# A hybrid attention, convolution and MoE step: x split once and kept in DRAM, GLU rows regrouped through DRAM, and a new order of TensorE work in the attention stage

### Which function is being tuned?

```python
z = rms_norm(x, g_mix) @ w_in                       # x: 1024 prompt rows and 64 sample rows, 1024 wide
q, k, v, a, b = split(z)                            # q 512, k 128, v 128, a 512, b 512 columns
q, k = rms_norm(q, g_q), rms_norm(k, g_k)           # over heads of 64
u = a * sigmoid(b)                                  # GLU
o = band_attention(q, k, v, ...)                    # windows of 128 past rows, 8 heads, softmax sinks
c = causal_depthwise(u, w_dw, b_dw)                 # 31 taps along the rows
c = silu(layer_norm(c)) @ w_pw + b_pw
x = x + concat(rms_norm(o, g_oa), rms_norm(c, g_oc)) @ w_out
x = x + moe(rms_norm(x, g_ffn))                     # 32 experts, top 2 of the best group
y = x + sigmoid(rms_norm(x, g_ple) @ w_ple_gate) * (p @ w_ple_proj)
```

### What was edited?

- In the GLU stage x is now read in natural order, and raw: the gain `g_mix` goes into the weights when they are split (`gained_parts`, `gained_lo`), and the rows' 1/rms goes into the evictions behind the products. `g_ple` is handled in the same way in the last stage, where `x2_norm` falls away.
- The parts of each tile (1 MB, high and low) are stored to DRAM (`keep_parts`), and the attention stage loads them (`load_parts`) into the buffer that its matmuls read. Its x loads, norms, transposes and evictions are gone.
- GLU rows of a tile are stored to DRAM and read back by phase, eight rows to a partition (`glu_by_phase`). The convolution's groups of 16 channels are now strided by 32: its transposes read, and its evictions write, every 32nd column.
- The last quad of convolution groups runs behind the q, k, v products of tile 0, and the first pair of q, k, v row blocks of tile t+2 ahead of the products with v of tile t.
- The first weight chunks wait for the gains: two small loads, one transpose, one eviction.

```diff
@@ -438,25 +445,44 @@
             buffer, signal, count = chunk_buffer(j)
             eng.wait_ge(signal, 16 * count)
             region_free(eng, j)
-            nc.scalar.activation(chunk_view(j, 0), buffer, ACT.Copy).then_inc(s_whi, 1)
+            hi = chunk_view(j, 0)
+            for at, k in gained_parts(j):
+                last = nc.scalar.activation(hi[at], buffer[at], ACT.Copy, scale=1.0 if k is None else gains[:, k:k + 1])
+            last.then_inc(s_whi, 1)
...
+        def gained_lo(out, hi, full, k):
+            return nc.vector.scalar_tensor_tensor(out, full, gains[:, k:k + 1], hi.bitcast(F32), ALU.mult, ALU.subtract)
+
+        def gained_parts(j):
+
+            whole = slice(None)
+            if j < 4:
+                return [((whole, i), 2 * j + i) for i in range(2)]
+            if j in J_QKV:
+                k, h = 2 * J_QKV.index(j), C // 2
+                return [((whole, 0), k), ((whole, 1, slice(0, h)), k), ((whole, 1, slice(h, C)), k + 1), ((whole, 2), k + 1)]
+            return [((whole,), None)]
+
         def mixer_lo(eng, which, signal, j):
             eng.wait_ge(s_whi, lo_count(j))
-            lo_part(which, chunk_view(j, 1), chunk_view(j, 0), chunk_buffer(j)[0]).then_inc(signal, 1)
+            hi, lo, full = chunk_view(j, 0), chunk_view(j, 1), chunk_buffer(j)[0]
+            for at, k in gained_parts(j):
+                last = lo_part(which, lo[at], hi[at], full[at]) if k is None else gained_lo(lo[at], hi[at], full[at], k)
+            last.then_inc(signal, 1)
...
@@ -470,11 +496,17 @@
         def x_source(t):
             return a["x_prompt"][0, t * P:(t + 1) * P, :] if t < TS else a["x_sample"][0]
 
-        def x_phase(t):
-
-            if t == TS:
-                return a["x_sample"][0]
-            return a["x_prompt"][0].rearrange("(p s) d -> s p d", s=PH)[PH - 1 - t]
+        def x_parts(n):
+
+            return ahl[:, n % 2, :, :].bitcast(F32)
+
+        def parts_out(eng, n):
+
+            eng.wait_ge(s_xo[n % 2], 16 * (n // 2 + 1))
...
@@ -533,12 +565,36 @@
         def _(sp):
             def load_x(n):
                 t = n % NT
-                if n >= 2:
-                    if n < 20:
-                        sp.wait_ge(s_xt, 2 * n - 2)
-                    else:
-                        sp.wait_ge(s_x1, n - 19)
-                sp.dma_start(xb[n % 2][0:rows_of(t), :], x_phase(t) if n < NT else x_source(t)).then_inc(s_x[n % 2], 16)
+                if 2 <= n < NT:
+                    sp.wait_ge(s_xt, 2 * n - 2)
+                    sp.wait_ge(s_ss, n - 1)
+                elif n in (2 * NT, 2 * NT + 1):
+                    sp.wait_ge(s_xt, 2 * NT)
+                elif n > 2 * NT:
+                    sp.wait_ge(s_x1, n - 19)
+                sp.dma_start(xb[n % 2][0:rows_of(t), :], x_source(t)).then_inc(s_x[n % 2], 16)
+
+            def keep_parts(n):
+                sp.wait_ge(s_xl, 2 * n + 2)
+                sp.dma_start(XD[n], x_parts(n)).then_inc(s_xo[n % 2], 16)
+
+            def load_parts(t):
+                if t == 0:
+                    sp.wait_ge(s_z, TS)
+                    sp.wait_ge(s_xo[1], 16 * 4)
+                if t == 1:
+                    sp.wait_ge(s_z, NT)
+                    sp.wait_ge(s_xo[0], 16 * 5)
+                if t >= 2:
+                    sp.wait_ge(s_z, NT + t - 1)
+                sp.dma_start(x_parts(NT + t), XD[t]).then_inc(s_x[(NT + t) % 2], 16)
+
+            def glu_by_phase(t):
+                sp.wait_ge(s_u, t + 1)
+                sp.dma_start(UD[t * P:(t + 1) * P], u_tile[t % 2]).then_inc(s_uo, 16)
+                sp.wait_ge(s_uo, 16 * (t + 1))
+                n = P // PH
+                sp.dma_start(u_all[t * n:(t + 1) * n], UD[t * P:(t + 1) * P].rearrange("(p s) c -> p s c", s=PH)).then_inc(s_ui, 16)
...
@@ -567,7 +623,8 @@
                     sp.dma_start(buffer, source).then_inc(signal, 16)
 
             load_x(0)
-            sp.dma_start(gmix, a["g_mix"][0].partition_broadcast(P)).then_inc(s_gm, 16)
...
@@ -581,10 +638,19 @@
             for row, name in enumerate(("b_dw", "g_cn", "b_cn")):
                 sp.dma_start(taps_in[TAPS + row:TAPS + row + 1, :], a[name]).then_inc(s_st, 16)
             sp.dma_start(vb[:, 3, :], a["cache_v"][0, 0].rearrange("t g d -> t (g d)")).then_inc(s_cv, 16)
-            for n in range(2, 2 * NT):
-                load_x(n)
-                if 2 <= n < 7:
+            for n in range(2, NT + 5):
+                if n < NT:
+                    load_x(n)
+                if n < 7:
                     load_chunk(n + 2)
+                if n - 2 < NT:
+                    keep_parts(n - 2)
+                if 0 <= n - 4 < TS:
+                    glu_by_phase(n - 4)
...
+                        at = PH - 1 - i
+                        sp.dma_start(T[at * CG:(at + 1) * CG, :, i + 2:i + 2 + TAPS], TD.rearrange("(c g) j -> c g j", c=CG)).then_inc(s_tapin, 16)
+                if n == NT + 3:
                     sp.wait_ge(s_u, NT)
                     sp.dma_start(o["new_conv_sample"][0, 0], u2[SAMPLE - HALO:SAMPLE, :]).then_inc(s_uos, 16)
+                    sp.dma_start(o["new_conv_prompt"][0, 0], UD[SEQ - HALO:SEQ]).then_inc(s_uos, 16)
...
@@ -982,15 +1044,19 @@
                 act.wait_ge(s_x[n % 2], 16 * (n // 2 + 1))
                 if n >= 1:
                     act.wait_ge(s_ss, n)
-                out = ssx[:, n:n + 1] if n < NT else ss2[:, n - NT:n - NT + 1]
-                square_sum(xb[n % 2], junk_of(qT if n < NT + 3 else mem[:, U0 + 7 * C:U0 + 8 * C], D), out, s_ss)
+                square_sum(xb[n % 2], junk_of(qT, D), ssx[:, n:n + 1], s_ss)
 
             def x_hi(n, half, b):
-                act.wait_ge(s_xt, 2 * n + half + 1)
+                act.wait_ge(s_xt, 2 * turned(n) + half + 1)
+                if 2 <= n < NT and half == 0:
+                    parts_out(act, n - 2)
                 nc.scalar.activation(ahl[:, n % 2, 0, half * C:(half + 1) * C], bank(b), ACT.Copy).then_inc(s_xh, 1)
 
 
             x_square(0)
...
@@ -1351,37 +1414,28 @@
             def dve_chunk(j):
                 mixer_lo(dve, nc.vector, s_wlv, j)
 
-            def x_norm(n):
-                dve.wait_ge(s_x[n % 2], 16 * (n // 2 + 1))
-                dve.wait_ge(s_rs, n + 1)
-                if n == 0:
-                    dve.wait_ge(s_gm, 16)
-                r = rsx[:, n:n + 1] if n < NT else rs2[:, n - NT:n - NT + 1]
-                nc.vector.scalar_tensor_tensor(xb[n % 2], xb[n % 2], r, gmix, ALU.mult, ALU.mult).then_inc(s_xn, 1)
-
             def x_lo(n, half, b):
-                dve.wait_ge(s_xh, 2 * n + half + 1)
+                dve.wait_ge(s_xh, 2 * turned(n) + half + 1)
                 at = slice(half * C, (half + 1) * C)
                 lo_part(nc.vector, ahl[:, n % 2, 1, at], ahl[:, n % 2, 0, at], bank(b)).then_inc(s_xl, 1)
...
             def ev(t):
 
                 zb = 2 + 2 * (t % 2)
                 dve.wait_ge(s_th, t + 1)
-                if t < TS:
-                    out, gate, value = u_all[:, :, t, :], by_group_of(pT[:, 0:C]), by_group_of(bank(zb))
-                else:
-                    out, gate, value = u2, pT[:, 0:C], bank(zb)
-                nc.vector.scalar_tensor_tensor(out, gate, 1.0, value, ALU.add, ALU.mult).then_inc(s_u, 1)
+                if 2 <= t < TS:
+                    dve.wait_ge(s_uo, 16 * (t - 1))
+                out, gate, value = u_tile[t % 2] if t < TS else u2, pT[:, 0:C], bank(zb)
+                chain(nc.vector.tensor_scalar(pT[:, 0:C], pT[:, 0:C], 1.0, rsx[:, t:t + 1], ALU.add, ALU.mult))
+                nc.vector.tensor_tensor(out, gate, value, ALU.mult).then_inc(s_u, 1)
 
             def conv_weights(g):
 
...
             dve_chunk(3)
             dve.wait_ge(s_id, 1)
             chain(nc.vector.tensor_reduce(same, ident.rearrange("p (s c) -> p c s", s=PH), AX.X, ALU.add))
             for t in range(NT):
-                x_lo(t + 1, 0, 0)
-                x_lo(t + 1, 1, 1)
-                x_norm(t + 2)
+                if t + 1 < NT:
...
@@ -1994,11 +2026,11 @@
 
             def turn_phases(k):
 
-                pe.wait_ge(s_u, TS)
+                pe.wait_ge(s_ui, 16 * TS)
                 if k >= 2:
                     pe.wait_ge(s_U, k - 1)
                 for i in range(4):
-                    rows = u_all[:, 4 * k + i, :, :].rearrange("p s c -> p (s c)")
+                    rows = u_groups[:, 4 * k + i, :]
                     last = nc.tensor.transpose(ps[:, 4 + k % 2, i * P:(i + 1) * P], rows, ident)
                 last.then_inc(s_Ut, 1)
...
-            for q in range(8):
+            for q in range(7):
                 conv_quad(q)
 
 
@@ -2036,8 +2068,8 @@
                         pe.wait_ge(s_sq, t)
                         pe.wait_ge(s_zev, t)
                         pe.wait_ge(s_v, t)
-                if pair in (0, 2):
-                    pe.wait_ge(s_xl, 2 * n + pair // 2 + 1)
+                if pair == 0:
```

(178 more changed lines are left out.)

90 lines of the change are left out of this document (23 added, 67 removed).

### Where does the old version spend its time?

The page is one execution under the profiler, slowest core; times in us unless marked ns, Lnnn a source line. Parts: engine busy times, 40 slices in busy tenths (PEclk is TensorE's granted clock), DMA queues, the critical chain, the costliest instruction groups (busy, mean ns, idle before and its releaser), DMA issues.

```text
span 1270.0 us, 18373 instructions
## 1 busy us (share of the span) xinstructions
PE 1223.4 (96%) x6397; PEld 1021.7 (80%) x6397; DVE 958.5 (75%) x968; ACT 716.7 (56%) x882; POOL 406.9 (32%) x397
## 2 busy tenths in 40 slices
PE   6999988899999999889999999999999999999998
PEld 5887976778788888478888888888888888877886
DVE  5223866788794225879999999999999999986662
ACT  4213315656672122357778777877777777764221
POOL 1000006675142000034554445443554445530000
PEclk9999999999999999999999999999999999999999
DMA  7831001100244121489999999999999999975521
GB/s 261 170 63 28 14 18 59 34 24 5 79 153 173 67 69 47 149 292 381 375 378 382 381 375 364 377 378 380 385 397 386 406 401 397 397 292 200 166 92 58
DMA packets 79569, 287.45 MB, mean 226 GB/s; under 512 B 32865, under 2 KB 35617, under 8 KB 54175
## 3 DMA queue, kind: packets, MB, share of 16 engines
q1 hardware_dynamic: 69294, 268.93, 57.2%
q0 software_dynamic: 10224, 17.85, 3.7%
HBM read 275.60 MB, written 30.60 MB: 241 GB/s over the span
## 4 chain that ended last, share of the span: by engine, by line
PE 54%; DVE 3%; DMA 1%; issue 1%; ACT 0%; POOLq 0%; POOL 0%; SPq 0%; DVEq 0%; ACTq 0%
PE ps L463 17%; PE ps L465 17%; PE ps L464 17%; PE ps L1932 4%; PE ps L1939 1%; DVE whl L444 1%; DMA mem<-y_rows 0%; DMA mem<-h_rows,mem 0%; DVE mem L1768 0%; DVE mem L1871 0%; DVE mem L1870 0%; DMA y_rows<-mem 0%; PE ps L2294 0%; DVE mem L1760 0%; DVE ahl L444 0%
## 5 line engine op out<-in xcount | busy, mean ns | idle before, releaser
L444 DVE TENSOR_TENSOR whl<-mem,whl 128x2048 fp32r<-128x2048 f32 (+2 forms) x216 | 489.5, 2268 | 36.7 <-ACT whl L1199 25.5
L463 PE MATMUL ps<-whl,ahl 128*128 128x512 f32 x1136 | 449.5, 396 | 4.7 <-DVE ahl L444 2.6
L1199 ACT ACTIVATE whl<-mem 128x2048 fp32r<-128x2048 f32 x202 | 387.3, 1919 | 96.4 <-PE ps L465 96.4
L465 PE MATMUL ps<-whl,ahl 128*128 128x512 f32 x1136 | 437.6, 385 | 0.0
L464 PE MATMUL ps<-whl,ahl 128*128 128x512 f32 x1136 | 436.9, 385 | 0.0
L463 PEld LDWEIGHTS ps<-whl,ahl 128*128 128x128 f32 x1136 | 215.4, 190 | 46.3 <-DVE whl L444 3.9
L465 PEld LDWEIGHTS ps<-whl,ahl 128*128 128x128 f32 x1136 | 214.4, 189 | 43.8
L464 PEld LDWEIGHTS ps<-whl,ahl 128*128 128x128 f32 x1136 | 215.0, 189 | 39.5
L900 POOL DMA_INDIRECT y_rows<-mem x35 | 94.0, 2687 | 293.1 <-DVE mem L1808 292.3
L785 POOL TENSOR_SCALAR mem<-mem 128x1 f32<-128x1 f32 (+2 forms) x68 | 20.4, 301 | 393.3 <-ACT mem L976 362.0
L976 ACT ACTIVATE mem<-mem 128x1024 bf16<-128x1024 f32 (+1 forms) x54 | 49.1, 909 | 161.8 <-DVE mem L1717 97.1
(11 more groups left out here) (231 smaller groups left out, 1325.9 us busy)
## 6 DMA issues: line engine op xcount, KB each, us to landing
mem<-in_w_e_gate SPq DMA_DIRECT2D x66, 1024.0 KB, 8.0
mem<-in_w_e_up SPq DMA_DIRECT2D x66, 1024.0 KB, 7.9
mem<-in_w_e_down SPq DMA_DIRECT2D x66, 1024.0 KB, 8.0
mem<-in_x_prompt SPq DMA_DIRECT2D x24, 512.0 KB, 3.4
mem<-y_rows SPq DMA_DIRECT2D x16, 512.0 KB, 4.8
mem<-in_w_in SPq DMA_DIRECT2D x4, 1024.0 KB, 11.5
mem<-in_w_out SPq DMA_DIRECT2D x4, 1024.0 KB, 6.3
h_rows<-mem SPq DMA_DIRECT2D x8, 512.0 KB, 2.6
```

What stands on the lines that cost most here:

```text
L444: return which.tensor_tensor(out, full, hi.bitcast(F32), ALU.subtract)
L463: nc.tensor.matmul(out, act_hi, whl[:, 0, w_at], start=first, stop=False)
L465: return nc.tensor.matmul(out, act_lo, whl[:, 0, w_at], start=False, stop=last)
L1199: nc.scalar.activation(whl[:, 0, slot * CH:(slot + 1) * CH], raw[c], ACT.Copy).then_inc(s_mhi, jobs)
```

### How long did it take before?

| what | value |
|---|---|
| median of three runs | 1278.44 us (1274.33 to 1278.86) |
| the profiled execution: its time / its span | 1271.74 us / 1270.0 us |
| TensorE (PE) busy in the span | 1223.4 us, 96% |
| VectorE (DVE) busy | 958.5 us, 75% |
| ScalarE (ACT) busy | 716.7 us, 56% |
| granted TensorE clock, mean | 0.997 of full speed |
| 128 to 160 us (convolution): PE / DVE busy | 30.68 / 28.96 of 32 us |
| 192 to 320 us (attention): PE / DVE busy | 116.09 / 102.28 of 128 us |
| 520 to 1000 us (experts): PE / DVE busy | 474.36 / 453.22 of 480 us |
| 1200 to 1270 us (last stage): PE busy | 65.15 of 70 us |
| transfers of 1024 KB of expert weights, median from issue to landing | 8.0 us |

### What was predicted before the run?

TensorE was taken to bound the kernel, busy 116 of 128 us in the attention stage; 14 (attention) + 1.5 (start) + 1 (GLU) + 1 (last stage) - 1.5 (convolution) = 16 us gained, giving 1262 us, range 1249 to 1273.

### Did it help?

The kernel needs nearly the same time, 0.44% more.

The changed kernel is slower: median 1281.77 us of 15 runs (1278.96 to 1286.55), against 1275.02 us for the kernel before, run 15 times beside it (1270.35 to 1279.67). The ratio is put at 1.0044, with a 95% interval of 1.0028 to 1.0059; the two medians alone give 1.0053. Forecast was 1262 us. The profiled execution of the changed kernel took 1286.55 us (span 1284.1 us), at the upper end of its runs; its span is 14.1 us longer than that before, of which the medians confirm 6.8 us.

The account below looks back on a forecast made before the run.

Parts of the forecast that it names:

- The step that failed: Stores and loads fall where DMA engines have room, a tile's parts asked for a step ahead: counted as nothing.
- The strongest way to a slower kernel: Attention-stage loads of parts don't run ahead; eight tiles each wait 8.0 us, 64 us against 16 gained, about 1326 us.
- The attention stage: 14 us gained: 8 from transposes, 3.6 from x eviction waits, 4.5 at products with v, less 2 of new wait.
- The waits of the products with v: Attention stage: 5.6 us waiting for the probabilities' copy, filled by a q, k, v block pair; 4.5 us counted.
- new waits: Attention stage: 2 us of new wait set against the gains.
- the dropped second split of x: Attention stage: sixteen sets of four transposes of x removed, worth 8 us, and 3.6 us of waits for x evictions.
- The convolution: 1.5 us lost, as VectorE is busy for 29 of 32 us and its weight splits come in smaller pieces.
- the lesser danger: Strided columns in the convolution: if doubled, its evictions cost 7 us.
- The start: Norm ahead of the first transposes goes, but ScalarE waits for first weights, which now also need gains: 1.5 us gained.
- start and GLU stage together: 1.5 us gained at the start, and 1 us in the GLU stage from one set of eight transposes fewer.
- The sum: Whole kernel: 14 + 1.5 + 1 + 1 - 1.5 = 16 us gained.
- the last stage: One norm fewer in the last stage, 1 us gained.

Follow-up runs that it names:

- run 15: Not a label but part of "run 15 times": the kernel before, unchanged, timed 15 times beside the changed kernel, median 1275.02 us.

### Why was the prediction wrong?

The main cause: the load of the sample rows of x went out 23.4 us later than before (114.0 against 90.6 us), TensorE stood for 21.0 us ahead of that tile's transposes, and ran at its lower clock for 5.5 us behind. With only the issue of 22 small loads moved out of that load's way, the kernel took 1258.1 us, 23.7 us less than the changed kernel and 16 us less than the kernel before. The gain on the engines was near the forecast; the order and the waits in SyncE's queue, which issues the loads, turned it into a loss.

- **The step that failed** was that the stores and loads "fall where the DMA engines have room and a tile's parts are asked for a step ahead, so I count nothing for them". What was put at nothing cost 23.7 us. Room on the DMA engines was the wrong thing to ask for: from 100 us, when TensorE ran dry, to 114 us, when the load that it needed went out, they were busy for 0.30 of the time, and with the same bytes in flow and the small loads elsewhere the wait was gone. What was short was the time of the one queue that issues. Each store of GLU rows to DRAM was followed, in that queue, by a wait until it had landed: 38.3 us up to 135 us. With the read of GLU rows put off by one tile that wait fell to 11.4 us, the sample load went out 13.5 us earlier, and the kernel took 1267.5 us.
- **That there was no slack was in the trace before**: the sample load's issue at 90.6 us, behind 25 us of small loads, then 4.9 us to land, then a square, the evictions of the tile ahead and the norm, one behind the other up to 99.7 us, and the transposes at 99.8 us. The change takes the norm, 1.3 us, out of that chain, and put 23 us into the queue ahead of it. With the small loads moved away the chain ended 2.8 us ahead of the transposes.
- **The strongest way to a slower kernel** that the prediction named was that the loads of parts in the attention stage would not run ahead, eight waits of 8.0 us. Those were the wrong loads: they ran ahead as forecast, and no wait of TensorE for one shows. The load that came late was an old one.
- **The attention stage** was to gain 14 us. From the first q, k, v product to the transpose of the sample convolution it took 176.6 us before and 163.9 us after, the 4.6 us of the convolution's last quad, now in that stretch, taken off: 12.7 us gained, and the same 163.9 us with the small loads moved. Some 1.7 us of that is the clock's, an estimate from the granted clock: before, it fell to 0.50 from 194 to 197 us, behind waits of 1.2 and 1.6 us of TensorE, while this stage ran at 1.00 in the traces of the changed kernel and of the one with the small loads moved. Such stretches stand in four of the five traces, each time elsewhere; whether the change removes them is not shown. The waits of the products with v fell by 5.0 us (4.5 forecast), and 2.5 us of new waits arose for probabilities and for q and k (2 forecast). The pair of q, k, v blocks put into those gaps takes 2.2 us in the trace before (168.37 to 170.55 us), not the 2.8 us that it was put at; the longest wait that it was to fill was 1.6 us. Putting the old order back cost 2.6 us in the medians, and the stretch then took 166.7 us, of which again some 1.7 us are a lower clock (0.50 from 308 to 311 us). So most of the gain, some 10 us by this estimate, is the dropped second split of x.
- **The convolution** was to lose 1.5 us. From its first transpose to the first q, k, v product, the moved quad added, it took 44.7 us before and 46.7 us after, with some 1.7 us of that at the lower clock (0.50 from 165 to 167 us), and 45.9 us with the small loads moved, at full clock: 1.2 us lost there. VectorE's splits of the q, k, v weights, now in smaller pieces, went from 7.0 to 9.4 us, and its evictions to every 32nd column from 282 to 375 ns each, not the doubling that was named as the lesser danger.
- **The start** was to gain 1.5 us and gained 0.6 us: the transposes came 3.5 us earlier, but the first weights landed only about 0.8 us earlier, and the first product hangs on those. With the small loads moved, the convolution stage began 1.0 us before its old time, where 2.5 us were counted for start and GLU stage together.
- **The sum** of 16 us came out nearly whole (16.2 us between the medians) once the queue was put in order, partly by chance. Between the two traces it was 15.4 us: 12.5 us up to the transpose of the sample convolution, the 1.7 us of clock in them; 0.6 us lost again up to the first expert; 1.8 us from there to the last transposes of the experts, where the trace before has another such stretch at the lower clock (0.50 from 563 to 565 us, some 1.7 us); and 1.7 us behind them, where 1 us was forecast for the last stage. So some 12 us of it are left for the change's work. The mean granted clock of the runs, 0.995 in the median before and 0.997 to 1.000 with the small loads moved, suggests that the medians too hold some of this.

The Trainium skill, "DMA: Bandwidth & Descriptors", section "Two DMAs through the same engine are not ordered", tells the author to wait on the first DMA's completion semaphore before issuing one that reads what it wrote. The kernel does so, and the trace shows the price when the issuing queue itself waits: up to 7.1 us each time. The same page of the Trainium skill, section "Issuing engines are not separate DMA queues", says that issuing from several engines saves only the sequencer's time, "which is usually small relative to the DMA itself". Here it was not small: four loads of router weights of 32 KB each held the queue for 11.2 us, all 22 small loads for 25 us, and with all of them moved the kernel took 23.7 us less.

### What carries over to other kernels?

Before a store, and a load that must wait for it, are added to a queue, list all that stands behind them in that queue, when each item was issued, and when its reader needs it, with every instruction that stands between the landing and that reader: what the queue's delay exceeds the smallest slack by is the price, however idle the DMA engines are. Issue a dependent read one round later than its store, so that the queue need not stand and wait (14.3 us here), and keep batches of small loads with long issue times behind the loads that an engine waits for next (23.7 us here). A detour through DRAM that saves a second split of the input was worth some 10 us here by the estimate above, once the queue was in order.

### What did the runs show of the hardware?

- Issue time does not go by a transfer's bytes: a 512 KB load of x held SyncE's queue for 0.3 to 1.5 us, four broadcast loads of sinks of 1 KB each for 5.9 us, four loads of router weights of 32 KB each for 11.2 us. Nor does it go by the form alone: of those four loads of sinks, all alike, one held the queue for 0.43 us and one for 4.17 us. What makes one long is not shown.
- A 256 KB store to DRAM, 2.1 us or more from issue to landing, took 6.0 us in the median while stores of parts and loads of x were in flight; the waits for eight of them held the queue for 41.8 us in the run with the small loads moved.
- VectorE's 128x128 evictions took a third longer, 375 ns in place of 282 ns, when they wrote every 32nd column of float32 and read their bias at that stride too; which of the two costs it is not taken apart. TensorE's 32 transposes that read every 32nd column show next to nothing: 276 ns in the median, 273 ns before.
